# A block-wise triangular inverse: the T product for upper rows only, its last stage for all units in one bank on four tiles of TensorE

### What is the reference?

```python
def step(state, inp):
    r_t, w_t, k_t, v_t, kk_t, a_t = inp
    sa = jnp.einsum('bhvk,bhk->bhv', state, -kk_t)
    state = (state * w_t[:, :, None, :]
             + sa[..., None] * (kk_t * a_t)[:, :, None, :]
             + v_t[..., None] * k_t[:, :, None, :])
    return state, jnp.einsum('bhvk,bhk->bhv', state, r_t)
...
h = h + jnp.einsum('btc,cd->btd', jnp.concatenate([y_a, y_b], axis=-1), w_out[layer])
return rms_norm(h, final_gain)
```

### Which lines change?

A of the chunks with odd number is written with its two heads in swapped halves of the partitions, into the second bank, by turns with the even chunks: a matmul pair becomes four on four 64x64 tiles. The units are laid out even chunks first, and d_neg, R and SA follow that layout. T1 is computed for the upper 32 rows of each 64 only, for all 16 units in one bank. Y2 and U2 do the same with 32-column products; units of odd chunks write to the other column tiles, and four copies or additions on ScalarE or VectorE move the parts back to their rows. U1 keeps its halves. SA of every chunk waits for the one U2. In the list U1 goes ahead of T1, and the jobs are spread anew. Beside it, a constant for the scan and the identity blocks are made by GpSimd at the start and not loaded, one third of the causal mask is gone, and ScalarE does one split behind four tanh of the decay.

```diff
@@ -77,7 +77,7 @@
 ORDER = [
     ("on", "dve", "lo", 0), ("xT", 0), ("xT", 1), ("xT", 2), ("xT", 3),
     ("w", "wd", 0), ("on", "dve", "lo", 1), ("on", "dve", "lo", 2), ("take", "wd"),
-    ("w", "k", 0), ("upw", 0), ("upw", 1), ("upa", 0), ("upa", 1), ("on", "dve", "lo", 4),
+    ("on", "pe sp pool", "w", "k", 0), ("upw", 0), ("upw", 1), ("on", "act", "w", "k", 0), ("upa", 0), ("upa", 1), ("on", "dve", "lo", 4),
     ("w", "k", 1), ("decay",),
     ("w", "k", 2), ("gains",),
     ("w", "k", 3), ("take", "k"), ("sq",), ("bk1",),
@@ -98,12 +98,12 @@
     ("w", "aq", 2), ("on", "dve", "lo", 22), ("scatter", 2),
     ("w", "aq", 3), ("rot", "aq", 0), ("rot", "aq", 1), ("scatter", 3),
     ("w", "ak", 0),
-    ("w", "ak", 1), ("Y1", 0), ("Y1", 1),
-    ("w", "ak", 2), ("T1", 0), ("U1", 0), ("qT", 0), ("qT", 1),
-    ("w", "ak", 3), ("T1", 1), ("U1", 1), ("rot", "ak", 0), ("Y2", 0),
-    ("w", "av", 0), ("U2", 0), ("R", 0), ("rot", "ak", 1),
-    ("w", "av", 1), ("SA", 0), ("vT", 1), ("bT", 1), ("Y2", 1), ("kT", 0), ("kT", 1), ("S", 0), ("gram", 1),
-    ("w", "av", 2), ("norm", 0), ("norm", 1), ("St", 0), ("Yc", 0), ("U2", 1),
+    ("w", "ak", 1), ("Y1", 0), ("Y1", 1), ("qT", 0),
+    ("w", "ak", 2), ("U1", 0), ("qT", 1), ("U1", 1),
+    ("w", "ak", 3), ("T1",), ("Y2",), ("rot", "ak", 0),
+    ("w", "av", 0), ("U2",), ("R", 0), ("rot", "ak", 1),
+    ("w", "av", 1), ("SA", 0), ("vT", 1), ("bT", 1), ("kT", 0), ("kT", 1), ("S", 0), ("gram", 1),
+    ("w", "av", 2), ("norm", 0), ("norm", 1), ("St", 0), ("Yc", 0),
     ("w", "av", 3), ("take", "av"), ("PT", 0), ("PT", 1), ("S", 1), ("norm", 2), ("norm", 3), ("R", 1),
     ("w", "gb", 0), ("vT", 2), ("bT", 2), ("SA", 1), ("gram", 2), ("PV", 0), ("PT", 2), ("PT", 3), ("St", 1), ("S", 2), ("Yc", 1),
     ("w", "gb", 1), ("R", 2), ("norm", 4), ("norm", 5), ("PV", 1), ("vT", 3),
...
@@ -432,11 +435,18 @@
         def rows32(par, b):
             return slice(64 * par + 32 * b, 64 * par + 32 * b + 32)
 
+        def rows_of(c, par):
+            at = 64 * (par ^ c % 2)
+            return slice(at, at + 64)
+
+        def place_of(c):
+            return c % 2 * TT + c // 2
+
         def filled16(bank):
             return bank[:, 0:8 * BASE].rearrange("p (u c) -> p u c", c=BASE)
 
         def filled32(bank):
-            return bank[:, 0:8 * 2 * BASE].rearrange("p (u c) -> p u c", c=2 * BASE)
+            return bank[:, :].rearrange("p (u c) -> p u c", c=2 * BASE)
 
         block = ctx.enter_context(nc.Block())
 
@@ -524,6 +534,11 @@
             nc.gpsimd.memset(v1[:, :, 0:C], 0.0).then_inc(zeroed, 1)
             nc.gpsimd.memset(pinc[:, :, 0:1], 1.0).then_inc(zeroed, 1)
             nc.gpsimd.memset(sav[0:C, :, :, :], 0.0).then_inc(zeroed, 1)
+            nc.gpsimd.memset(scan[:, :], 1.0).then_inc(ones_in, 1)
+            nc.gpsimd.memset(blk[:, 1, :], 0.0).then_inc(ones_in, 1)
+            pool.wait_ge(ones_in, 2)
+            nc.gpsimd.memset(scan[:, :].rearrange("p (a b) -> p a b", b=C)[:, :, 0:1], 0.0).then_inc(scan_done, 1)
+            nc.gpsimd.memset(blk[:, 1, 0:BASE * BASE:BASE + 1], 1.0).then_inc(inv_step, 1)
             def split_lo(n):
 
                 hi_ready(pool, n)
...
@@ -686,12 +701,17 @@
                     copy_out(item, prT[:, a[0] % 2, :], lambda b: b[:, 0:3 * P])
                 elif kind == "PV":
                     act.wait_ge(ya_done, a[0] + 1)
-                    taken(act, "U2", 1)
+                    taken(act, "U2")
                     A(y_hi[:, a[0], :], banks[PLACE[item][0]][:, 0:SEQ], ACT.Copy).then_inc(ya_hi, 1)
                 elif kind in ("Y1", "Y2"):
                     act.wait_ge(s_const, 16)
                     if kind == "Y2":
-                        copy_out(item, y_sb[:, 8 * a[0]:8 * a[0] + 8, 2 * BASE:C], filled32)
+                        y = filled32(full_bank(act, item))
+                        for odd in range(2):
+                            for par in range(2):
+                                us = slice(8 * odd, 8 * odd + 8)
+                                ins = A(y_sb[rows32(par, 0), us, 2 * BASE:C], y[rows32(par, odd), us, :], ACT.Copy)
+                        empty(ins, item)
                     else:
                         act.wait_ge(y_zero, 1)
                         copy_out(item, y_sb[:, 8 * a[0]:8 * a[0] + 8, BASE:2 * BASE], filled16, scale=cn("row_mask")[:, 0:1])
...
@@ -826,7 +846,6 @@
                 neg = banks[PLACE[("neg",)][0]][:, 0:BASE * BASE].rearrange("p (i j) -> p i j", i=BASE)
                 prod = blk[:, 3, :].rearrange("p (i j) -> p i j", i=BASE)
                 if first == 1:
-                    V.tensor_copy(blk[:, 1, :], cn("block_eye")).then_inc(inv_step, 1)
                     full_bank(dve, ("neg",))
                 for i in range(first, last):
                     dve.wait_ge(inv_step, 2 * i - 1)
...
@@ -868,7 +887,8 @@
                         t, c = (b[:, 2 * j:2 * j + 2, :].rearrange("p a b -> p (a b)") for b in (thw, cs))
                         V.tensor_scalar(t, t, 1.0, None, ALU.add).then_inc(thw1_done, 1)
                         dve.wait_ge(thw1_done, j + 1)
-                        V.tensor_tensor_scan(c, cn("scan"), t, 0.0, ALU.mult, ALU.add).then_inc(cs_done, 1)
+                        dve.wait_ge(scan_done, 1)
+                        V.tensor_tensor_scan(c, scan[:, :], t, 0.0, ALU.mult, ALU.add).then_inc(cs_done, 1)
 
                 elif kind == "gains":
 
@@ -914,7 +934,7 @@
                     for cc in range(2):
                         for par in range(2):
                             src = bank[64 * cc:64 * cc + 64, 0:TT * P].rearrange("p (t a s) -> p t a s", a=PAIRS, s=32)
-                            dst = nrm[64 * par:64 * par + 64, :].rearrange("p (t b a) -> p t b a", t=TT, b=2)
+                            dst = nrm[rows_of(cc, par), :].rearrange("p (b t a) -> p t b a", t=TT, b=2)
                             ins = V.tensor_scalar(dst[:, :, cc, :], src[:, :, :, par], 1e-24, -1.0, ALU.max, ALU.mult)
                     empty(ins, item)
                     taken(dve, "nT")
...
@@ -1013,26 +1034,26 @@
                     dve.wait_ge(ya_hi, p + 1)
                     empty(V.tensor_tensor(y_lo[:, p, :], y, y_hi[:, p, :].bitcast(f32), ALU.subtract), item)
                 elif kind in ("T1", "U1", "U2"):
-                    half = a[0]
-                    if kind == "T1":
-
-                        b, turn = PLACE[("U1", half)]
-                        dve.wait_ge(filled[b], turn + 1)
                     bank = full_bank(dve, item)
-                    us = slice(8 * half, 8 * half + 8)
-                    if kind == "T1":
-                        d = t_inv[:, us, 0:BASE]
-                        ins = V.tensor_tensor(d, filled16(bank), d, ALU.add)
-                    elif kind == "U1":
+                    if kind == "U1":
+                        us = slice(8 * a[0], 8 * a[0] + 8)
                         for par in range(2):
                             for b in range(2):
                                 r = rows32(par, b)
                                 d = u_inv[r, us, 2 * BASE * b + BASE:2 * BASE * b + 2 * BASE]
                                 ins = V.tensor_tensor(d, filled16(bank)[r], d, ALU.add)
                     else:
-                        for par in range(2):
-                            r = rows32(par, 0)
-                            ins = V.tensor_copy(u_inv[r, us, 2 * BASE:C], filled32(bank)[r])
+                        for half in range(2):
+                            full_bank(dve, ("U1", half))
+                        for odd in range(2):
+                            us = slice(8 * odd, 8 * odd + 8)
+                            for par in range(2):
+                                r, d = rows32(par, odd), rows32(par, 0)
+                                if kind == "T1":
+                                    product = bank[:, 0:UNITS * BASE].rearrange("p (u c) -> p u c", c=BASE)
+                                    ins = V.tensor_tensor(t_inv[d, us, 0:BASE], product[r, us, :], t_inv[d, us, 0:BASE], ALU.add)
+                                else:
+                                    ins = V.tensor_copy(u_inv[d, us, 2 * BASE:C], filled32(bank)[r, us, :])
                     empty(ins, item)
                 elif item in (("take", "ga"), ("take", "gb")):
 
...
@@ -1335,17 +1356,21 @@
                     ins = mm(bank[:, i * SEQ:(i + 1) * SEQ], spread_sb[:, ch:ch + P], rk_hl[:, :], start=True, stop=True)
                 fill(ins, ("bonus", j))
 
-            def a_matrix(half):
-                bank = free_bank(pe, ("A", half))
+            def a_matrix():
+
+                both = [free_bank(pe, ("A", odd)) for odd in range(2)]
                 pe.wait_ge(kr_done, 2)
                 pe.wait_ge(bk_done, 2)
                 for n in range(8):
-                    c, p = 2 * half + n // PAIRS, n % PAIRS
-                    u = p * CHUNKS + c
-                    for par in range(2):
```

(82 more changed lines are left out.)

### What does the profiler show before the change?

The page is one execution under the profiler, slowest core; times in us unless marked ns, Lnnn a source line. Parts: engine busy times, 40 slices in busy tenths (PEclk is TensorE's granted clock), DMA queues, the critical chain, the costliest instruction groups (busy, mean ns, idle before and its releaser), DMA issues.

```text
span 183.6 us, 4845 instructions
## 1 busy us (share of the span) xinstructions
PE 173.6 (95%) x1972; PEld 151.0 (82%) x1972; DVE 119.8 (65%) x294; ACT 94.0 (51%) x182; POOL 88.0 (48%) x52
## 2 busy tenths in 40 slices
PE   7899999999999998999998999998999999999980
PEld 6789999899999886888886878796888797888870
DVE  0797758958323899990226859477546869865681
ACT  4794999743427750224635057562624378261342
POOL 4047548999765833036997304522055053654000
PEclk9999999999999999999999999999999999999998
DMA  6999734677278523799565700523003403530033
GB/s 218 305 342 367 265 130 132 200 224 278 48 129 325 187 104 75 193 178 300 171 223 195 226 14 2 138 94 118 2 11 109 118 0 114 187 161 0 4 114 114
DMA packets 14742, 28.08 MB, mean 153 GB/s; under 512 B 7552, under 2 KB 7936, under 8 KB 14720
## 3 DMA queue, kind: packets, MB, share of 16 engines
q1 hardware_dynamic: 14576, 27.57, 47.6%
q10 hardware_dynamic: 144, 0.20, 0.3%
HBM read 25.93 MB, written 1.84 MB: 151 GB/s over the span
## 4 chain that ended last, share of the span: by engine, by line
PE 61%; DVE 10%; DMA 9%; ACT 7%; issue 5%; POOL 3%; SPq 2%; ACTq 0%; DVEq 0%
PE bank L1166 13%; PE bank L1168 12%; PE bank L1167 12%; DMA a_scratch<-kk 4%; DMA w_raw<-in_ga 3%; POOL w_lo L530 3%; PE bank L1387 2%; DMA xt<-in_x 2%; DVE blk L833 2%; ACT w_hi L562 2%; PE bank L1430 2%; SPq L485 2%; DVE blk L836 2%; PE bank L1482 1%; PE bank L1406 1%
## 5 line engine op out<-in xcount | busy, mean ns | idle before, releaser
L530 POOL TENSOR_TENSOR w_lo<-w_raw,w_hi 128x1024 fp32r<-128x1024 f32 x34 | 81.9, 2422 | 71.1 <-ACT w_hi L562 71.1
L562 ACT ACTIVATE w_hi<-w_raw 128x1024 fp32r<-128x1024 f32 x39 | 41.1, 1060 | 32.8 <-DMA w_raw<-in_ak 14.0
L1166 PE MATMUL bank<-u_hi,w_hi 128*128 128x256 f32 x144 | 41.5, 288 | 0.0
L1167 PE MATMUL bank<-u_hi,w_lo 128*128 128x256 f32 x144 | 40.7, 283 | 0.0
L1168 PE MATMUL bank<-u_lo,w_hi 128*128 128x256 f32 x144 | 40.7, 283 | 0.0
L1166 PEld LDWEIGHTS bank<-u_hi,w_hi 128*128 128x128 f32 x144 | 27.6, 191 | 1.1 <-POOL w_lo L530 0.4
L1167 PEld LDWEIGHTS bank<-u_hi,w_lo 128*128 128x128 f32 x144 | 27.6, 192 | 0.0
L1168 PEld LDWEIGHTS bank<-u_lo,w_hi 128*128 128x128 f32 x144 | 27.6, 192 | 0.0
L1166 PE MATMUL bank<-w_hi,u_hi 128*128 128x512 f32 x48 | 19.5, 406 | 0.0
L1167 PE MATMUL bank<-w_hi,u_lo 128*128 128x512 f32 x48 | 18.7, 391 | 0.0
L1168 PE MATMUL bank<-w_lo,u_hi 128*128 128x512 f32 x48 | 18.7, 390 | 0.0
(11 more groups left out here) (217 smaller groups left out, 315.0 us busy)
## 6 DMA issues: line engine op xcount, KB each, us to landing
w_raw<-in_wo SPq DMA_DIRECT2D x8, 512.0 KB, 3.6
w_raw<-in_k SPq DMA_DIRECT2D x4, 512.0 KB, 6.2
w_raw<-in_r SPq DMA_DIRECT2D x4, 512.0 KB, 5.1
w_raw<-in_v SPq DMA_DIRECT2D x4, 512.0 KB, 4.4
w_raw<-in_ga SPq DMA_DIRECT2D x4, 512.0 KB, 6.3
w_raw<-in_aq SPq DMA_DIRECT2D x4, 512.0 KB, 7.9
w_raw<-in_ak SPq DMA_DIRECT2D x4, 512.0 KB, 4.9
w_raw<-in_av SPq DMA_DIRECT2D x4, 512.0 KB, 5.7
```

What stands on the lines that cost most here:

```text
L530: nc.gpsimd.tensor_tensor(w_lo[n % SLOTS][:, :, :], w_raw[n % RAW_SLOTS][:, :, :], w_hi[n % SLOTS][:, :, :].bitcast(f32), ALU.subtract).th ...
L562: A(w_hi[n % SLOTS][:, :, :], w_raw[n % RAW_SLOTS][:, :, :], ACT.Copy).then_inc(hi_done, 1)
L1166: mm(out, a_hi, b_hi, start=first, stop=False, skip_group_check=True)
L1167: mm(out, a_lo, b_hi, start=False, stop=False, skip_group_check=True)
```

### How fast was the old version?

| | |
|---|---|
| time, median of 3 runs | 186.41 us (186.04 to 188.05) |
| the profiled execution | 185.7 us, its span 183.6 us |
| granted TensorE clock | 0.996 |
| TensorE busy | 173.6 us (95%) |
| VectorE busy | 119.8 us (65%) |
| ScalarE busy | 94.0 us (51%) |
| GpSimd busy | 88.0 us (48%) |
| DMA | 28.08 MB |

### What happened to the run time?

New time over old: 0.9898, so faster.

The changed kernel took 183.9 us (median of 4 runs, 182.87 to 185.34) against 186.59 us of the kernel before beside it; ratio 0.9898, 95% interval 0.9849 to 0.9946. In a later set it took 182.87 us (6 runs, 181.96 to 184.8) against 186.08 us, ratio 0.9828, interval 0.9785 to 0.9871. So it is faster, by 1 to 2%.

What follows compares the result with a forecast made beforehand. TensorE was taken as the bound where the change acts. Savings of 0.6 (T1), 1.2 (Y2, U2), 0.2 ("issue" gap), 0.3 (A) and 0.4 (head) sum to 2.7 us, giving 183.7 us, range 182.4 to 186.0 us.

Steps and rivals of the forecast that it cites:

- the doubling: Jobs Y1 to U2: T1 for upper rows saves 0.6 us, Y2 and U2 1.2 us, a shorter "issue" gap 0.2 us.
- the head: Start of the kernel: fewer constants loaded and the tanh earlier give the chain through DRAM 0.4 us back.
- The terms of the sum: T1 0.6, Y2 and U2 1.2, "issue" gap 0.2, A 0.3 and head 0.4 us, together 2.7 us.
- 0.3 for A: A's 2.1 us of TensorE should halve, 1.0 us off; only 0.3 counted because the chain through DRAM follows.
- Tiles that share rows: If tiles with the same rows do not overlap, A, Y2 and U2 gain nothing: about 185.3 us; no separate chance.
- a gap marked "issue": Gap of 0.6 us on TensorE, placed ahead of U2, that may go; 0.2 us counted.
- as counted for Y2 and U2: On four tiles the 32 matmuls of each were expected in the time of one half: 1.2 us saved.
- T1 was to save 0.6 us: T1 before was 64 matmuls, 64 of this size taking 1.22 to 1.25 us; upper rows alone save 0.6 us.
- The four short copies for one: Partition-shifted copies on ScalarE and VectorE; weight pieces of some 3 us between the steps should hide them.
- The way to end slower: T1, key rotation and U2 queue on VectorE ahead of SA; TensorE stands 2 to 4 us: 188 us; slower by over 1%: 0.06.

### Why the time fell as forecast, and which steps missed

**The main cause.** The kernel is bound by TensorE, which was busy for 95% of the span, and the change made its small jobs shorter. A is 32 fp32 matmuls. Issued in turns over four 64x64 tiles (quarters of the array), they hold TensorE for 1.2 and not 2.1 us; with A issued on two tiles again it took 1.9 us, and the stretch from A to the bonus took 0.73 us more. The second halves of Y2 and U2 are gone, because one job over four tiles does both: the part behind the first solve fell from 79.49 to 78.2 us. With T1, Y2 and U2 issued on two tiles the stretch from the doubling (the jobs Y1 to U2) to the first solve took 18.87 us; it took 18.03 us in a trace with these jobs on four tiles (and the head as before); neither trace has a gap.

In the kernel's own time one part alone is not seen. With A alone on two tiles it took 182.94 us, with T1, Y2 and U2 alone on two tiles 183.56, with the head alone as before 183.35, and the changed kernel itself 183.9 in one set and 182.87 in another. With A, Y2 and U2 on two tiles and the head as before it took 184.79 us, ratio 0.9917. That is 1.9 us above the later set (ratio 0.9828, the intervals do not meet) and 0.9 us above the first (ratio 0.9898, the intervals overlap). So the tiles and the head are about half of the gain by the later set. The other half is left, by subtraction, for the 32 matmuls fewer of T1 and the merged list together.

**The number, and luck in it.** 2.7 us were counted from the 186.4 us of before, for 183.7 us; the change took 183.9 and later 182.87 us. The terms of the sum are less good. In the first trace the errors cancel: from A to the bonus 1.62 us came where 0.3 for A and 0.4 for the head were counted, and the doubling gave 0.15 us (1.22 behind the first solve, less 1.07 ahead of it) where 2.0 were counted. In the second trace it gave 1.6 us.

**Tiles that share rows.** The prediction took it that they overlap, and named the opposite as a way to 185.3 us. They overlap: in A the single record is as long as before (221 and 220 ns), and the time of the 64 records together is nearly halved.

**A: mis-sized.** The prediction counted 0.3 us for A and expected the rest to be lost in the wait at the bonus, behind the chain through DRAM and the inversion. 0.73 us arrived there, and that wait of 0.56 us is gone in every trace of a changed kernel. What removed the wait is not settled. Before, the store of A took 7.8 us to land; in the changed kernel's traces and its variants 5.9 to 7.2 us. The wait did not come back with A on two tiles nor with the head as before, nor with both, so neither of them explains it, and one trace of before can't tell a cause from chance.

**The head: mis-sized by its kind.** 0.4 us was counted. The traces of before and after show no gain (29.18 and 29.11 us from the first transpose to A). But in all three traces of variants with the head as before, a weight piece came later than the 18.56 us of the kernel before, at 19.14, 19.50 and 19.87 us, and TensorE waited 0.4, 1.0 and 0.9 us for ScalarE. From the first transpose to A these traces took 29.9 to 30.2 us, and the six with the new order, which have no such wait, 29.0 to 29.6 us. So the new order buys safety from a late transfer, worth 0 to 1 us by the execution.

**The doubling: one saving smaller than counted, and a cost left out.** For T1, Y2 and U2 1.8 us were counted, and 0.2 more for a gap marked "issue" (TensorE waits for nothing that the profile shows), taken as something that might go. Behind the first solve 1.2 to 1.3 us came, as counted for Y2 and U2. Ahead of it T1 was to save 0.6 us. With the gaps taken off, that stretch fell from 18.31 us to 18.22 and 18.10 in the two traces of the changed kernel, and to 18.03 in one with no gap: by 0.1 to 0.3 us. Some of the rest is seen in the chain of waits: U1 and the transposes of q, with as many matmuls as before, stand in four separate pieces that take 2.48 us. Before they took about 2.24 us: 1.02 for the transposes, and half of two pieces of 1.22 us that T1 and U1 shared.

The larger miss is the gap. The prediction put it ahead of U2 and treated it as a remainder; it stood inside U2, behind the first record, and it is a limit on how many instructions TensorE can run in a short time. In the first trace the stretch from the doubling to the first solve got longer by 1.07 us, as two gaps of 0.86 and 0.92 us stood in T1 and U2 in place of the one of 0.62. In the second trace, with 0 and 0.55 us of gaps, it got shorter by 0.28.

**What the gaps are.** TensorE's instructions arrive in packets of 16 KB, about 256 instructions. The gaps lie 254 to 256 instructions apart, inside jobs, where no semaphore is waited for. Counted from the start, every such gap in T1, Y2 or U2 lies behind matmul record 974 or behind 1101 or 1102, whichever of these jobs stands there: the 0.62 us of the kernel before (1101), all those of the changed kernel, and the two stalls of about 4 us with T1 issued twice (1102). With 48 instructions put ahead of the stream the gap in T1 moved from record 46 to record 22 of the job, just those 24 matmul records with their loads. With the matmuls of T1 issued twice, and nothing else altered, 256 instructions ran in some 1.4 us and TensorE stood for 3.84 us at the next boundary, record 46 of Y2; the kernel took 188.5 us. Where such a gap stood, the way from one boundary to the first record behind the next took 4.4 to 6.1 us in the traces, and the transfer of a packet began 2.2 to 3.0 us ahead of the end of the gap (at 96.31 and 98.52 us with T1 twice). Boundaries 4.0 to 5.0 us apart, counted on in steps of 127 matmul records in the same part of the kernel, were also crossed with no gap. That a packet is asked for when the one before it is begun fits these numbers but was only inferred from them; why it takes 4 us once and 6 us another time was not tried. The Trainium skill, page "Runtime: NRT & Kernel Launch", section "Instruction fetch mechanics", tells of a FIFO refilled in 16 KiB blocks of 256 instructions and calls the cost of crossing a boundary "mostly hidden". The trace agrees on the block; the cost was hidden at most boundaries here, but not at some of those within about 5 us of the one before, and not where 256 instructions ran in 1.4 us.

**Fewer instructions were worth more than their time.** In the merged list T1 stands directly ahead of Y2. T1 for the upper rows is 128 instructions less there. Their time is 0.6 us, but with all 64 matmuls the same list cost 5.6 us more (188.5 in one run against 182.9 us). In the trace the stretch with T1 grew by 6.1 us: 3.3 of gap, 0.6 of matmuls and 2.0 of the clock. Without the shorter T1 the merged jobs would have made the kernel slower than before (188.5 against a median of 186.2 us). With the tiles and the head undone as well, issuing T1 twice took the kernel from 184.79 us (12 runs) to 191.43 us (6 runs).

**VectorE and ScalarE.** The four short copies for one, and the first solve that waits for all units, cost TensorE nothing in any trace: no wait of TensorE for them is seen, as forecast. The way to end slower that the prediction named, a queue on VectorE, did not come; what did make a variant slower was the stream of instructions.

### What carries over to other kernels?

Small matmuls that share row groups but not column groups overlap if they are issued by turns over the tiles; the order of issue alone was worth 0.7 us of TensorE in 32 matmuls, though the time of the whole kernel did not show it. Where TensorE runs many tiny matmuls, count instructions between the large ones: here each fp32 matmul is four, two matmul records with a weight load each. 254 of them in 4.0 to 5.0 us sometimes came in without a stall and sometimes with one of up to 1.2 us, and 256 in 1.4 us cost a stall of 3.8 us. So dense jobs are to be spread between weight pieces, and cutting instructions may bring far more than their busy time. Read an "issue" gap in the middle of a job as a question about the stream, and take a second trace before its length is believed: one kernel had 1.8 and 0.55 us of it.

### What did the runs show of the hardware?

A stall of 3.8 us on TensorE also cost the clock: the granted clock was 1.00 ahead of it, 0.58 in the stretch from 96 to 99 us, where it ends, and 0.50 (1.2 GHz) until about 103 us, and a matmul of 512 columns took 0.43 and not 0.23 us, about 2 us in all. The gaps of 0.6 to 1.2 us left it at 1.00. The Trainium skill, page "TensorE: Matmul & The Clock Gate", section "What's actually happening", says that the throttled state is the default and activity releases it; the trace agrees.

Warm-up matmuls at the start are not free room: 16 records ended at 6.4 to 7.9 us in the traces, about when the input was there (7.2 to 7.5 us where TensorE waited for it), and 40 records held TensorE until 12.65 us, so that the whole kernel ended 5 us later.
